# Expert weights in 16 KB runs, with TensorE reading every eighth or fourth column in return

## The chip, the core and the metric

The kernel runs on one core of one Trainium2 chip. Its time is the device time of one execution in microseconds (us); the median of three timed runs stands for the kernel before. Beside the timed runs one execution was profiled, and all rows below come from it. The engines are called TensorE or PE (matrix products, with its weight loads shown as PEld), VectorE or DVE, ScalarE or ACT, GpSimd or POOL and SyncE or SP.

## What is computed

A decoder trunk of two layers works on 512 tokens of 1,024 float32 features. Each layer adds a mixer (gated linear attention, in layer 0 beside differential attention) and then a hierarchical mixture of experts. The change touches the experts alone. There are 16 of them; each token picks one group of four and then two experts of it:

```python
for e in range(N_EXPERTS):
    act = jax.nn.silu(hf @ w_gate[e]) * (hf @ w_up[e])
    y = y + combine[:, e:e + 1] * (act @ w_down[e])
```

`w_gate[e]` and `w_up[e]` are 1024 x 512, `w_down[e]` is 512 x 1024, all float32: 2 MB each, 6 MB for an expert, 96 MB for a layer.

## The kernel before

**One block per expert.** The kernel gathers up to 96 rows of tokens for an expert (CAP = 96), and each of the 16 blocks of a layer does one expert. For gate and up the contraction is over 1,024 features, in 8 steps of 128 (KD = 8); for down it is over 512, in 4 steps of 128. A weight thus lies in SBUF as 128 partitions by 8 runs of 512 values, and the activations have to be transposed, so that the same 128 features lie on the same partitions.

**Which feature lies where.** `load` (L649) writes weight row `k * 128 + p` to partition `p`, run `k`. So step `k` of a product needs features `k * 128` to `k * 128 + 127`, and `rows_T` (L1363) transposes the columns `c * P:(c + 1) * P` of the gathered rows `xg`, eight times 128 columns. `act_T` (L1372) does the same with `act`, four times. In TensorE the rows to be transposed are the stationary side (the weight load), and the identity `ident` is the moving side. The rows of the first expert come in another way: L1343 multiplies the normalized tokens `h` (stationary, 128 columns at a time) with a one-hot matrix, 8 x 4 products, each of two instructions, so 64 a layer.

**Three products for one.** Each weight is split in two parts: ACT copies the high part (`high`, L870), DVE subtracts it from the weight and leaves the low part (`low`, L1824). `three` (L1109 to L1111) multiplies high by high, high by low and low by high. A block has 24 such products of 512 columns for gate, 24 for up and 24 for down.

**What sets the order.** Every engine runs a list written out by hand. On TensorE `block_pe` (L1395) does, for block b, gate of expert b + 1 with `act_T(b)` in its middle, then `rows_T(b + 2)`, then down of b, then up of b + 1. It waits for the low parts (`wait_low`), for the rows (`xgT_ready`) and for the transposed activation (`actT_ready`, set by DVE at L1882). On ACT `block_act` (L1028) and on DVE `block_ve` (L1872) copy and subtract in the same order. Blocks 3 to 12 run in a hardware loop of two blocks, called a pair here. On SP `block_loads` (L682) issues the next load into one of six 16 KB buffers as soon as the product that read that buffer has ended (`taken`), about 24 us before the load's data are split. POOL gathers the rows (L799, L765) by an indirect DMA.

Of the kernel before, what the change touches and what calls it, by code (L numbers as in the profile page):

```python
# [13 lines left out]
P = 128  # L14
# [73 lines left out]
def build(nc, t):  # L88
# [3 lines left out]
    KD = D // P  # L92
# [11 lines left out]
    CAP = 96  # L104
# [133 lines left out]
    with ctx:  # L238
# [275 lines left out]
        def bank(key):  # L514
            return PS[:, bk.uses[key][0], :]
# [72 lines left out]
        def _(sp):  # L588
# [48 lines left out]
            for l in range(NL):  # L637
                n = first_group[l]
                if l == 0:
                    load_heads_params()  # L640
                    for i, (_, c) in enumerate(EVEN):
                        if i == 4:
                            load_late_params(0)
                        if i:
                            load_group(n + i, cols(t["even_w_in"][0], c))
                    for c in range(2):
                        load_group(n + len(EVEN) + c, cols(t["even_w_out"][0], c))

                def load(name, e, dst, done):  # L649

                    src = t["moe_w_" + name][l, bass.ds(e, 1)].rearrange("a (k p) n -> p (a k) n", p=P)
                    if name == "down":
                        dst = dst.rearrange("p (k c) n -> p k (c n)", c=2)
                    sp.dma_start(dst, src).then_inc(done, 16)

                def expert(name, e, p0, par=0):
                    j = place(l, p0, par)
                    load(name, e, ew[j][:], ew_loaded[j])

                def taken(name, b):  # L660

                    bk.wait_full(sp, (name, l), b)
                    sp.sem_inc(group_taken, 1)


                for pos, (name, e, last_use) in enumerate((
                        ("gate", 0, ("out", l, NT - 1)), ("up", 0, ("wo", l, 0, NT - 1)), ("gate", 1, ("wo", l, 1, NT - 1)))):
                    bk.wait_full(sp, last_use)
                    expert(name, e, pos)
                for i in range(NT):  # L670

                    sp.wait_ge(h_ready, NT * (2 * l + 1) + i + 1)
                    sp.dma_start(hbuf[l][i * P:(i + 1) * P, :], h[:, i]).then_inc(h_stored, 16)

                expert("down", 0, 3)
                expert("up", 1, 4)
                sp.wait_ge(h_stored, 16 * NT * (l + 1))
                bk.wait_full(sp, ("route", l))
                bk.wait_full(sp, ("xgT", l))
                expert("gate", 2, 5)  # L680

                def block_loads(b, par, before="down"):  # L682

                    taken(before, b - 1 if before == "down" else b)
                    expert("down", b + 1, DOWN + 3, par)
                    taken("up", b)
                    expert("up", b + 2, UP + 3, par)
                    if not (isinstance(b, int) and b == NE - 3):
                        taken("gate", b + 1)
                        expert("gate", b + 3, GATE + 6, par)  # L690

                block_loads(0, 0, "gate")
                with sp.Fori(0, (NE - 4) // 2) as k:
                    block_loads(k * 2 + 1, 1)
                    block_loads(k * 2 + 2, 0)
                block_loads(NE - 3, 1)
                taken("gate", NE - 2)
                expert("down", NE - 1, LAST)

                sp.wait_ge(eid_ready, l + 1)  # L700
                more = sp.value_load(eid[0:1, 15:16], min_val=0, max_val=NX)
                with sp.If(more > 0):
                    bk.wait_full(sp, ("down", l), NE - 1)
                    with sp.Fori(0, NX) as b:

                        sp.wait_ge(ov_pe[l], b * 4 + 1)
                        sp.sem_inc(group_taken, 1)
                        e = sp.value_load(eid[0:1, bass.ds(b, 1)], min_val=0, max_val=NE - 1)
                        for g, name in enumerate(("gate", "up", "down")):
                            load(name, e, ew[g][:], ov_loaded[l])  # L710
                    sp.wait_ge(ov_pe[l], NX * 4 + 1)
                if l + 1 < NL:
                    n = first_group[1]
                    for g, last_use in enumerate((("up", NE - 2), ("gate", NE - 1))):

                        bk.wait_full(sp, (last_use[0], l), last_use[1])
                        sp.dma_start(raw[(n + g) % 2][:], cols(t["odd_w_in"][0], MIX[1][g][1])
                                     ).then_inc(w_loaded[(n + g) % 2], 16)
                    for i in range(2, len(MIX[1])):
                        if i == 4:  # L720
                            load_late_params(1)
                        load_group(n + i, cols(t["odd_w_in"][0], MIX[1][i][1]))
                    for c in range(2):
                        load_group(n + len(MIX[1]) + c, cols(t["odd_w_out"][0], c))
# [377 lines left out]
        def _(pe):  # L1102
# [23 lines left out]
            for l in range(NL):  # L1126
# [213 lines left out]
                bk.acquire_in_loop(pe, key, 0)  # L1340
                for c in range(KD):
                    for i in range(NT):
                        ins = pe.matmul(PS[:, 4 + c // 4, c % 4 * CAP:(c % 4 + 1) * CAP], h[:, i, c * P:(c + 1) * P],  # L1343
                                        oh0[:, i], start=i == 0, stop=i == NT - 1)
                ins.then_inc(bk.filled(key), 1)

# [10 lines left out]
                def wait_low(pos, b, part):  # L1357
                    if pos < 2:
                        pe.wait_ge(w_lo_first, SPLITS * (2 * l + pos) + part + 1)
                    else:  # L1360
                        pe.wait_ge(w_lo, b * (3 * SPLITS) + low_count(l, pos, part))

                def rows_T(b):  # L1363
                    key = ("xgT", l)
                    pe.wait_ge(gathered, b * 16 + 16 * l * (NE - 1))
                    bk.acquire_in_loop(pe, key, b)
                    for c in range(KD):
                        ins = pe.transpose(PS[:, 4 + c // 4, c % 4 * CAP:(c % 4 + 1) * CAP],
                                           xg[0:CAP, c * P:(c + 1) * P], ident[0:CAP, 0:CAP])
                    ins.then_inc(bk.filled(key), 1)  # L1370

                def act_T(b):  # L1372
                    key = ("actT", l)
                    pe.wait_ge(act_ready, b + (l * NE + 1))
                    bk.acquire_in_loop(pe, key, b)
                    for c in range(DE // P):
                        ins = pe.transpose(bank(key)[:, c * CAP:(c + 1) * CAP], act[0:CAP, c * P:(c + 1) * P],
                                           ident[0:CAP, 0:CAP])
                    ins.then_inc(bk.filled(key), 1)

# [54 lines left out]
                with pe.If(more > 0):  # L1435
# [5 lines left out]
                    with pe.Fori(0, NX) as b:  # L1441
                        pe.wait_ge(ov_gathered[l], b * 16 + 16)
                        for c in range(KD):
                            ins = pe.transpose(PS[:, 4 + c // 4, c % 4 * CAP:(c % 4 + 1) * CAP],
                                               xg[0:CAP, c * P:(c + 1) * P], ident[0:CAP, 0:CAP])
                        ins.then_inc(ov_pe[l], 1)
                        pe.wait_ge(ov_act[l], b * 4 + 1)
                        pe.wait_ge(ov_loaded[l], b * 48 + 48)
                        for g in range(2):
                            for k in range(KD):  # L1450
                                ins = pe.matmul(PS[0:CAP, g, :], xgT[:, k], ew[g][:, k, :], start=k == 0,
                                                stop=k == KD - 1)
                        ins.then_inc(ov_pe[l], 1)
                        pe.wait_ge(ov_ve[l], b + 1)
                        for c in range(DE // P):
                            ins = pe.transpose(PS[:, 6, c * CAP:(c + 1) * CAP], act[0:CAP, c * P:(c + 1) * P],
                                               ident[0:CAP, 0:CAP])
                        ins.then_inc(ov_pe[l], 1)
                        pe.wait_ge(ov_act[l], b * 4 + 3)
                        for c in range(2):  # L1460
                            for k in range(DE // P):
                                ins = pe.matmul(PS[0:CAP, 2 + c, :], actT[:, k], ew[2][:, 2 * k + c, :],
                                                start=k == 0, stop=k == DE // P - 1)
                        ins.then_inc(ov_pe[l], 1)
                        pe.wait_ge(ov_act[l], b * 4 + 4)
# [513 lines left out]
```

## Time and profile before

| | before |
|---|---|
| median of 3 timed runs (lowest, highest) | 1287.82 us (1285.38, 1289.57) |
| profiled execution | 1285.25 us, of that a span of 1283.5 us |
| PE, DVE, ACT busy | 1180.3, 914.7, 674.1 us |
| mean granted clock of TensorE | 0.968 |
| DMA packets, bytes | 129,423, 281.75 MB |
| expert loads | 96 of 2,048 KB |

The expert stretch of layer 0 lies between about 349 and 663 us of the span, that of layer 1 between about 953 and 1267 us. Busy time is a share of all stages together; within the expert stretches it has to be read from windows. A PE record goes on after the engine has taken up the next instruction, so the pace at which instructions follow each other is shorter than the length of one record.

### The profile page before, as it was taken

The numbers are of one execution on the slowest core, as the hardware profiler recorded it, in microseconds if no ns is written. First come the engines' busy times: TensorE is split into PE (matmuls) and PEld (weight loads), VectorE is DVE, ScalarE is ACT, GpSimd is POOL, SyncE is SP. The second block draws the span as 40 slices with busy tenths as digits, with TensorE's granted clock in tenths as the row PEclk, the third lists the DMA queues.
The fourth block names the chain that finished last, engine by engine and source line by source line (L and its number), as shares of the span: only waits on it lengthen the run. The fifth ranks groups of instructions, "written<-read, shape, count | busy, mean of one in ns | idle before, by whom it ended". The sixth has DMA issues, their size and how long they took to land.

```text
span 1283.5 us, 16959 instructions
## 1 busy us (share of the span) xinstructions
PE 1180.3 (92%) x5788; PEld 898.5 (70%) x5788; DVE 914.7 (71%) x1251; ACT 674.1 (53%) x843; POOL 97.3 (8%) x128
## 2 busy tenths in 40 slices
PE   5999879999799999999878999999979999999986
PEld 4776669878776766766646688887876666667663
DVE  4646668656579888888967247646558898888886
ACT  4335651134347778777733242132426777787862
POOL 1120000000010000000030000001001100000003
PEclk9999999999899999999989999999979999999998
DMA  6231110123599999999860240113169999999955
GB/s 221 91 89 66 66 66 1 66 73 125 187 331 363 366 385 390 384 382 384 332 220 1 70 136 15 66 66 131 66 257 303 368 381 381 383 391 385 381 203 209
DMA packets 129423, 281.75 MB, mean 220 GB/s; under 512 B 18945, under 2 KB 19457, under 8 KB 129361
## 3 DMA queue, kind: packets, MB, share of 16 engines
q1 hardware_dynamic: 119680, 246.98, 53.2%
q0 software_dynamic: 5888, 20.97, 5.3%
q10 hardware_dynamic: 3792, 12.98, 2.7%
q8 instruction: 37, 0.61, 0.2%
q14 instruction: 26, 0.21, 0.1%
HBM read 262.05 MB, written 18.87 MB: 219 GB/s over the span
## 4 chain that ended last, share of the span: by engine, by line
PE 57%; DVE 25%; issue 9%; ACT 6%; POOL 1%; DMA 1%; DVEq 1%; ACTq 0%; SPq 0%
PE PS L1109 16%; PE PS L1111 15%; PE PS L1110 15%; DVE expert_w_low L1824 10%; PE PS L1213 4%; DVE group_low L1612 2%; PE PS L1343 2%; ACT weight_high L870 1%; PE PS L1148 1%; DVE xgT_low L1832 1%; DVE act L1845 1%; DVE score_max L1743 1%; DVE G L1502 1%; PE PS L1323 1%; DVE hT_low L1596 1%
## 5 line engine op out<-in xcount | busy, mean ns | idle before, releaser
L1824 DVE TENSOR_TENSOR expert_w_low<-expert_w,weight_high 128x1024 fp32r<-128x1024 f32 x368 | 426.5, 1221 | 75.0 <-ACT weight_high L870 71.3
L870 ACT ACTIVATE weight_high<-expert_w 128x1024 fp32r<-128x1024 f32 x384 | 375.5, 1049 | 69.6 <-PE PS L1111 61.9
L1109 PE MATMUL PS<-weight_high,xgT_high 128*96 128x512 f32 x512 | 204.5, 399 | 2.6 <-DVEq L1834 2.6
L1111 PE MATMUL PS<-weight_high,xgT_low 128*96 128x512 f32 x512 | 203.2, 397 | 0.0
L1110 PE MATMUL PS<-expert_w_low,xgT_high 128*96 128x512 f32 x512 | 202.1, 395 | 0.0
L1109 PE MATMUL PS<-group_high,hT_high 128*128 128x512 f32 x416 | 172.2, 414 | 13.9 <-DVEq L1599 9.5
L1111 PE MATMUL PS<-group_high,hT_low 128*128 128x512 f32 x416 | 165.3, 397 | 0.0
L1110 PE MATMUL PS<-group_low,hT_high 128*128 128x512 f32 x416 | 165.0, 397 | 0.0
L1109 PE MATMUL PS<-weight_high,actT_high 128*96 128x512 f32 x256 | 104.3, 407 | 19.4 <-DVEq L1882 18.9
L1612 DVE TENSOR_TENSOR group_low<-group_w,group_high 128x1024 fp32r<-128x1024 f32 x68 | 80.8, 1223 | 43.4 <-ACT group_high L894 39.5
L1109 PEld LDWEIGHTS PS<-weight_high,xgT_high 128*96 128x96 f32 x512 | 83.3, 163 | 36.0 <-DVEq L1834 2.7
L1111 PEld LDWEIGHTS PS<-weight_high,xgT_low 128*96 128x96 f32 x512 | 83.1, 162 | 36.1
L1110 PEld LDWEIGHTS PS<-expert_w_low,xgT_high 128*96 128x96 f32 x512 | 83.5, 163 | 34.5
L1111 PE MATMUL PS<-weight_high,actT_low 128*96 128x512 f32 x256 | 102.1, 399 | 0.0
L1109 PEld LDWEIGHTS PS<-group_high,hT_high 128*128 128x128 f32 x416 | 80.0, 192 | 31.1 <-DVEq L1599 10.9
L1110 PE MATMUL PS<-expert_w_low,actT_high 128*96 128x512 f32 x256 | 101.5, 396 | 0.0
L1111 PEld LDWEIGHTS PS<-group_high,hT_low 128*128 128x128 f32 x416 | 79.8, 192 | 18.0
L1110 PEld LDWEIGHTS PS<-group_low,hT_high 128*128 128x128 f32 x416 | 80.1, 193 | 15.0
L894 ACT ACTIVATE group_high<-group_w 128x1024 fp32r<-128x1024 f32 x68 | 69.7, 1057 | 27.3 <-PE PS L1111 21.7
L1213 PEld LDWEIGHTS PS<-Q,K 128*128 128x128 f32 x512 | 63.6, 199 | 12.4 <-DVEq L1669 6.5
L1213 PE MATMUL PS<-Q,K 128*128 128x64 f32 (+1 forms) x512 | 63.8, 280 | 8.1 <-DVEq L1669 5.7
L1109 PEld LDWEIGHTS PS<-weight_high,actT_high 128*96 128x96 f32 x256 | 41.8, 163 | 41.0 <-DVEq L1882 16.5
(251 smaller groups left out, 1469.9 us busy)
## 6 DMA issues: line engine op xcount, KB each, us to landing
expert_w<-in_moe_w_gate SPq DMA_DIRECT2D x32, 2048.0 KB, 13.7
expert_w<-in_moe_w_up SPq DMA_DIRECT2D x32, 2048.0 KB, 15.0
expert_w<-in_moe_w_down SPq DMA_DIRECT2D x32, 2048.0 KB, 13.5
group_w<-in_even_w_in SPq DMA_DIRECT2D x6, 2048.0 KB, 7.8
group_w<-in_odd_w_in SPq DMA_DIRECT2D x6, 2048.0 KB, 8.1
y_rows<-yb ACTq DMA_DIRECT2D x30, 384.0 KB, 6.1
group_w<-in_even_w_out SPq DMA_DIRECT2D x2, 2048.0 KB, 7.9
h_rows<-h SPq DMA_DIRECT2D x8, 512.0 KB, 11.3
```

What stands on the lines that cost most here:

```text
L870: act_(hi, w, ACT.Copy).then_inc(w_hi, 1)
L894: act_(hi, w, ACT.Copy).then_inc(g_hi_ready, 1)
L1109: pe.matmul(out, ah, bh, start=first, stop=False)
L1110: pe.matmul(out, ah, bl, start=False, stop=False)
L1111: return pe.matmul(out, al, bh, start=False, stop=final)
L1148: ins = pe.transpose(bank(k)[:, c * P:(c + 1) * P], src[:, i, d:d + P], ident[:])
L1213: ins = pe.matmul(out, K[:, c, cols], q, start=True, stop=True)
L1323: ins = pe.matmul(bank(key)[:, i * NR:(i + 1) * NR], xT[:, k, i * P:(i + 1) * P], rw[:, k, :], start=k == 0, stop=k == KD - 1)
L1343: ins = pe.matmul(PS[:, 4 + c // 4, c % 4 * CAP:(c % 4 + 1) * CAP], h[:, i, c * P:(c + 1) * P], oh0[:, i], start=i == 0, stop=i == NT - 1)
L1502: ins = stt(dst[:, c * dv:(c + 1) * dv], z[:, c * dv:(c + 1) * dv], rstd[:, c:c + 1], outer(c), ALU.mult, ALU.mult)
L1612: tt(lo, w, hi.bitcast(F32), ALU.subtract).then_inc(g_lo_ready, 1)
L1824: tt(lo, w, hi.bitcast(F32), ALU.subtract).then_inc(w_lo, 1)
```

## The change

The weight row `8 * p + k` (gate and up) or `4 * p + k` (down) now goes to partition `p`, step `k`. A partition's 8 or 4 rows are neighbours in memory, so what a partition gets is one run of 16 KB, instead of eight of 2 KB (gate, up) or four of 4 KB (down). The features of step `k` are then `k`, `k + 8`, `k + 16` and so on, and whatever TensorE transposes has to be taken in that order: from `xg` and `h` every eighth column (a step of 32 bytes), from `act` every fourth (16 bytes). The moving side, the places written in PSUM, all waits and the order of the instructions on every engine stay. The products of weights stay as well. Three of the changed lines stand in a branch for experts with more than 96 rows.

```diff
                 def load(name, e, dst, done):
-                    src = t["moe_w_" + name][l, bass.ds(e, 1)].rearrange("a (k p) n -> p (a k) n", p=P)
+                    src = t["moe_w_" + name][l, bass.ds(e, 1)].rearrange("a (p k) n -> p (a k) n", p=P)
                     if name == "down":
                         dst = dst.rearrange("p (k c) n -> p k (c n)", c=2)
...
-                        ins = pe.matmul(PS[:, 4 + c // 4, c % 4 * CAP:(c % 4 + 1) * CAP], h[:, i, c * P:(c + 1) * P],
+                        ins = pe.matmul(PS[:, 4 + c // 4, c % 4 * CAP:(c % 4 + 1) * CAP], h[:, i].rearrange("p (j k) -> p k j", k=KD)[:, c],
                                         oh0[:, i], start=i == 0, stop=i == NT - 1)
...
+                xg_cols = xg[0:CAP].rearrange("p (j k) -> p k j", k=KD)
+                act_cols = act[0:CAP].rearrange("p (j k) -> p k j", k=DE // P)
+
                 def rows_T(b):
...
                         ins = pe.transpose(PS[:, 4 + c // 4, c % 4 * CAP:(c % 4 + 1) * CAP],
-                                           xg[0:CAP, c * P:(c + 1) * P], ident[0:CAP, 0:CAP])
+                                           xg_cols[:, c], ident[0:CAP, 0:CAP])
...
-                        ins = pe.transpose(bank(key)[:, c * CAP:(c + 1) * CAP], act[0:CAP, c * P:(c + 1) * P],
+                        ins = pe.transpose(bank(key)[:, c * CAP:(c + 1) * CAP], act_cols[:, c],
                                            ident[0:CAP, 0:CAP])
```

## Rows read from the trace of the kernel before

**Rows 1.** Chain that ended last, by engine, whole span.
```profile
PE 57%; DVE 25%; issue 9%; ACT 6%; POOL 1%; DMA 1%; DVEq 1%; ACTq 0%; SPq 0%
```

**Rows 2.** One pair: us; PE, PEld, DVE, ACT, POOL busy; clock; DMA share, GB/s.
```profile
497.20:533.50 36.30, 35.72 (x169) 25.26 (x168) 31.64 (x31) 28.60 (x32) 2.22 (x4) 1.00 1.04 386
```

**Rows 3.** Waits (us, times, longest): 424 to 606, last row 372 to 424.
```profile
ACT weight_high L870 <- PE PS L1111: 21.4, 20, 1.6
...
PE PS L1109 <- DVEq L1882: 2.3, 2, 1.6
```

**Rows 4.** SP and ACT in order; landing of L654's loads, 497 to 534.
```profile
498.30 0.37 SPq L654 DMA_DIRECT2D expert_w<-in_moe_w_down  x1
...
522.23 2.01 ACT L870 ACTIVATE weight_high<-expert_w 128x1024 fp32r<-128x1024 f32 x2 [0.84 <-PE PS L1111]
...
DMA to landing us min/median/max: 14.4/15.4/15.9
```

**Rows 5.** PEld and PE, 509 to 511: start, us, what, idle before.
```profile
509.13 0.87 PEld L1368 LDWEIGHTS PS<-ident,xg 96*128 96x128 f32 x8
509.36 0.82 PE L1368 MATMUL PS<-ident,xg 96*128 96x96 f32 x8
510.76 0.46 PE L1109 MATMUL PS<-weight_high,actT_high 128*96 128x512 f32 x1 [0.58 <-DVEq L1882]
```

**Rows 6.** Records of L1368 and L1343: ns min/median/max, first and last start.
```profile
L1368 PEld LDWEIGHTS PS<-ident,xg x240: 137/140/143, 371.1 to 1223.3; 96*128 96x128 f32 x120
L1343 PEld LDWEIGHTS PS<-first_onehot,h x128: 192/192/333, 349.2 to 962.8; 128*128 128x128 f32 x128
L1343 PE MATMUL PS<-first_onehot,h x128: 274/275/498, 349.2 to 962.8; 128*128 128x96 f32 x128
```

**Rows 7.** Two stretches, instructions of L1343 alone: us, PE, PEld, clock, DMA.
```profile
349.00:353.00 4.00, 3.77 (x18) 3.80 (x19) 0.50 1.01 411
355.00:358.50 3.50, 3.50 (x33) 3.50 (x33) 1.00 1.04 396
```

**Rows 8.** DVE records of L1781, L1782 and L1693.
```profile
L1781 DVE TENSOR_TENSOR r_ge<-r_ge,earlier x2: 491/491/491, 342.1 to 946.1; 128x320 f32<-128x320 f32 x2
L1782 DVE TENSOR_TENSOR r_dif<-r_ge x2: 720/721/722, 342.6 to 946.7; 128x320 f32<-128x320 f32 x2
L1693 DVE TENSOR_TENSOR K<-K,C x4: 685/686/689, 201.3 to 782.3; 128x512 f32<-128x512 f32 x4
```

**Rows 9.** PE records of L1213 at two of its levels, from 774 and 806.
```profile
L1213 PE MATMUL PS<-Q,K x16: 220/273/274, 774.0 to 775.7; 128*128 128x64 f32 x16
L1213 PE MATMUL PS<-Q,K x16: 217/275/275, 806.7 to 808.3; 128*128 128x64 f32 x16
```

**Rows 10.** Chain in order of time, pieces of the three changed lines: start, us.
```profile
349.23 9.80 PE PS L1343 x64
371.51 0.68 PE PS L1368 x8
416.33 0.33 PE PS L1377 x4
...
597.53 0.33 PE PS L1377 x4
```

**Rows 11.** Costliest groups, DVE's subtractions: busy us, mean ns, idle before.
```profile
L1824 DVE TENSOR_TENSOR expert_w_low<-expert_w,weight_high 128x1024 fp32r<-128x1024 f32 x368 | 426.5, 1221 | 75.0 <-ACT weight_high L870 71.3
L1612 DVE TENSOR_TENSOR group_low<-group_w,group_high 128x1024 fp32r<-128x1024 f32 x68 | 80.8, 1223 | 43.4 <-ACT group_high L894 39.5
```

**Rows 12.** DMA queues: packets, MB, share of 16 engines.
```profile
q1 hardware_dynamic: 119680, 246.98, 53.2%
q8 instruction: 37, 0.61, 0.2%
```

**Rows 13.** POOL in order, and landing of L799's gathers.
```profile
362.32 1.41 POOL L799 DMA_INDIRECT xg<-h_rows,idx  x1 [22.66 <-DVEq L1918]
DMA to landing us min/median/max: 7.0/7.2/7.4
```

More of the change, by code:

```diff
@@ L1444, in _ @@
                             ins = pe.transpose(PS[:, 4 + c // 4, c % 4 * CAP:(c % 4 + 1) * CAP],
-                                               xg[0:CAP, c * P:(c + 1) * P], ident[0:CAP, 0:CAP])
+                                               xg_cols[:, c], ident[0:CAP, 0:CAP])
                         ins.then_inc(ov_pe[l], 1)
@@ L1455, in _ @@
                         for c in range(DE // P):
-                            ins = pe.transpose(PS[:, 6, c * CAP:(c + 1) * CAP], act[0:CAP, c * P:(c + 1) * P],
+                            ins = pe.transpose(PS[:, 6, c * CAP:(c + 1) * CAP], act_cols[:, c],
                                                ident[0:CAP, 0:CAP])
```

## The prediction

> **What bounds the kernel now.** I read the chain of waits by engine first. It gives PE 57% of the span and DVE 25%, and DMA 1% [rows 1]. The change touches only the two expert stretches, so I then read the busy time of each engine there. In a steady pair of experts (36.3 us; the loop body holds two) PE is busy 35.72 us, DVE 31.64 and ACT 28.60, with the clock granted in full. The 16 DMA engines are busy at 1.04 of the time and move 386 GB/s [rows 2]. So two things look full there, PE and the DMA engines, and the question is which one is waited for.
>
> The list of waits over 424 to 606 us answers it: ACT's copies into the high part of a weight, the only readers that a load releases directly, wait for PE 20 times (21.4 us), and no row names an expert load [rows 3]. A load shows the same from the other side. The "down" load issued at 498.30 belongs to an ACT copy that begins at 522.23, and the loads of this stretch land 14.4 to 15.9 us after their issue, so it is there about 8 us early [rows 4]. PE's own wait is 0.58 us a pair, in front of the "down" products [rows 5]. That is all the slack PE has.
>
> **The change part by part.** No instruction comes, goes or changes place, and no wait is added. Three things differ.
>
> *The loads.* Each 2,048 KB load of a gate or an up now comes as 1,024 pieces of 2 KB, of a down as 512 of 4 KB; after the change as 128 pieces of 16 KB. I take 0 for this part: nobody waits for a load, and what would become earlier is covered by the 8 us above. The end on the losing side is a rival below.
>
> *The transposes.* Each block transposes 8 times 128 columns of xg and 4 times 128 columns of act. The columns are the stationary side, so it is the weight load that now reads every eighth or fourth column. The moving side is still the identity and the output still packed. Today's pace comes from the groups on the chain: four take 0.33 us, 82 ns each, and eight 0.68 [rows 10]. The group's first load begins 0.23 us ahead of its first pass, beside the last 512-column product [rows 5].
>
> What a load takes of this I get from the one-hot products of L1343, whose loads have 128 columns as well and whose moving side has the same 96. At full clock 33 records of 275 ns [rows 6] touch 3.5 us [rows 7], one every (3.5 + 0.275) / 33 = 114 ns. As 96 moving columns can pass in 82, I take it that the load sets this pace. Its record is 192 ns [rows 6], 78 ns longer than the pace. The transposes' load record is 140 ns [rows 6], which leaves 62 ns, less than the pace of 82: their loads are hidden under the moving pass, with 20 ns to spare.
>
> No row shows TensorE loading spaced columns. The nearest row is on DVE: L1782 subtracts a table of 320 elements whose second input steps by four elements (16 bytes), and takes 721 ns where L1781, the same size and both inputs packed, takes 491 [rows 8]. That is 230 / 320 = 0.72 ns more per element. A packed element costs (1223 - 491) / (1024 - 320) = 1.04 ns, by L1612. A step of two costs DVE nothing more: L1693, 512 elements of which every second is read, takes 686 ns, and packed it would be 491 + 192 x 1.04 = 691 [rows 8, 11]. TensorE's own spaced row is of that harmless kind: in the first level of L1213 (774 us) the moving side takes every second column, and it shows 273 ns against 275 where runs are eight long (807 us) [rows 9]. So it does not speak for a step of four or eight.
>
> The Trainium skill (SBUF — State Buffer, Specifications (TRN2)) says that a read needs two hits in one 16-byte line for full bandwidth, and that each step to a new line costs. The DVE rows agree with it on both sides of two hits; no run here shows it for TensorE. By that rule the sum below stands; by L1213 alone it would be zero.
>
> I take the DVE row's extra, since it is the only row with one element used out of four: 128 x 0.72 = 92 ns a load. The bounds are 0 (a spaced read of the same 128 columns can save nothing, as the moving pass sets the pace) and DVE's whole time per such element: 1.04 + 0.72 = 1.76 ns, or 225 ns a load.
>
> With 62 + 92 = 154 ns a load, the pace becomes 154 ns, 72 more. The first load of a group stays hidden, so a block pays 7 + 3 = 10 of these, a pair 20 x 0.072 = 1.44 us. PE's idle 0.58 us goes first, so a pair gets 0.86 us longer, and by then PE is the bound throughout. From the act transposes at 416.33 us to those at 597.53 there are 5 pairs a layer [rows 10]: 4.3 us. Ahead of them the chain holds 8 xg and 4 act transposes (10 paces, 0.72 us), and at the end 4 act transposes (0.22) [rows 10]. In the two blocks between 372 and 416 us PE waits 2.3 us for DVE [rows 3], more than the 2 x 0.72 that they get, and I take the last blocks behind 606 to be covered likewise. A layer: 5.2 us, both 10.5.
>
> *The first expert's products.* L1343 has 64 products a layer, all on the chain, 9.80 us [rows 10]. 18 of them touch the 3.77 us from 349.23 to 353, at half clock (granted 0.50, the 1.2 GHz level): 213 ns each [rows 7]. From 9.80 = 0.213 c + 0.114 (64 - c) follow 25 at half and 39 at full clock. The load sets their pace, so at full clock they pay all 92 ns: 3.6 us a layer, 7.2 in both. At half clock a column is read every 213 / 128 = 1.66 ns, about as slowly as DVE reads a spaced one; I count nothing (if the extra came on top, 25 x 0.092 = 2.3 us a layer).
>
> Sum: 10.5 + 7.2 = 17.7 us. The profiled execution took 1285.25 us (span 1283.5), which gives 1303.0; it lies 2.6 us under the median of 1287.82, so I forecast 1305 for the median after.
>
> At the upper bound, 225 ns a load: a pace 143 ns longer, a pair 2.86 - 0.58 = 2.28 us, 11.4 a layer, with 1.43 + 0.43 at the ends and 0.6 that PE's waits of the first blocks no longer cover; the products 39 x 0.111 + 25 x 0.012 = 4.6. Together 18.5 a layer, 36.9, and at the median 1324.7.
>
> **The rivals.**
> *The spaced columns cost nothing that shows.* Either TensorE reads them at full rate, or its loads get at most 20 ns longer and stay under the moving pass. Then the time is 1285.25 plus 0 to 2, at the median 1288 (1285 to 1291), no change. For it: L1213, and the 20 ns of cover. Against it: DVE's 721 against 491. It decides where the extra is under 0.16 ns a column.
>
> *The whole spaced-read time.* TensorE's reads fall to DVE's pace of 1.76 ns a column: the 1324.7 above. For it: by the 62 ns above TensorE reads a packed column in 0.48 ns against DVE's 1.04, so a limit by reads would weigh more. Against it: the same row fits a fixed extra as well.
>
> *Faster, because the loads were a hidden bound.* The DMA engines are at 1.04 and larger pieces would thin that. The most there is to win is PE's wait, 0.58 us x 5 x 2 = 5.8 us, and only if DVE and ACT, which end that wait, were slowed by the traffic: 1282. Against it: DVE's subtraction takes 1221 ns in the expert stretch and 1223 in the projections outside it [rows 11].
>
> *The pieces of 16 KB are slow.* The only ones in this trace are those of q8, the instructions: 37 in 0.2% of 16 engines' span, 41 us, so 1.1 us each, about 240 GB/s on 16 engines [rows 12]. The stretch needs 386; a pair would take 36.3 x 386 / 240 = 58 us, and some 300 us would be added. Their destination is another, and 2 KB pieces reach 386, so this is unlikely; it decides only where the loads fall under about 350 GB/s. A small form: layer 0's first row gather is issued at 362.32 and lands 7.0 to 7.4 us later, by 369.7, and its transposes start at 371.51 [rows 10, 13]. If its rows queue behind larger pieces by more than 1.8 us, PE waits there, 2 us a layer at most.
>
> **How the numbers follow.** The forecast (an extra of about 0.72 ns a column; own range 1293 to 1316) 0.36, no cost that shows 0.35, the whole spaced-read time 0.17, slow pieces 0.05, faster 0.07. About 0.3%, 4 us, is what a measurement of this kernel can tell from no change. The no-cost case goes to "same" but for a little, the forecast and the two dear cases to "slower": faster 0.08, same 0.36, slower 0.56. The range reaches down to the no-cost case, 1284, and up to the full spaced read, 1326; outside are the faster case, slow pieces and a little more at the top, under 0.2.
>
> **What would show it.** In the profile after: load records of L1368 and L1377 at 230 ns instead of 140 (230 to 300 and still longer: the upper bound; up to 160: no cost), groups of four at 0.55 us on the chain instead of 0.33, L1343 at 284 ns a load and 13.4 us on the chain. PE's wait before "down" goes from the steady pairs, and a pair takes 37.2 us. The queue of the loads drops from 119,680 packets by 32 x (1,024 + 1,024 + 512) and gains 96 x 128, to about 50,000 [rows 12], and landing gets shorter without moving anything. A wait of ACT for an expert load, or a pair as long as now with longer records, would make this wrong.

## The result, and the profile after

Three runs of the changed kernel took 1303.90 to 1305.88 us, with a median of 1304.48, against 1287.82 before: 16.7 us longer, a ratio of 1.0133 with a 95% interval of 1.0104 to 1.0163 (13.4 to 21.0 us). The profiled execution has a span of 1304.1 us, 20.6 more than before. Of these, 4.2 us lie ahead of the first changed instruction: L1343 starts at 353.46 us instead of 349.23, though TensorE has the same list of work up to there. This start varies between executions: two kernels below that keep the old loads have it at 353.37 and 351.92 us, one that has only the new loads at 347.72.

TensorE's share of the chain that ended last went from 57 to 61% [rows 1]:

```profile
PE 61%; DVE 21%; issue 9%; ACT 5%; DMA 1%; POOL 1%; DVEq 1%; ACTq 0%; POOLq 0%; SPq 0%
```

One steady pair (the columns of [rows 2]), the waits of five pairs (434.7 to 616.7 us), and PE around the transposes of xg (as [rows 5]). L1371 and L1380 are the transposes of xg and act, L1368 and L1377 before; L1885 was L1882. Three dots mark lines left out.

```profile
508.20:544.70 36.50, 36.21 (x170) 26.06 (x169) 31.76 (x31) 28.56 (x33) 2.22 (x4) 1.00 1.01 387
...
ACT weight_high L870 <- PE PS L1111: 21.0, 20, 1.5
...
PE PS L1109 <- DVEq L1885: 1.1, 4, 0.3
...
520.61 1.02 PE L1371 MATMUL PS<-ident,xg 96*128 96x96 f32 x8
...
521.93 0.47 PE L1109 MATMUL PS<-weight_high,actT_high 128*96 128x512 f32 x1 [0.29 <-DVEq L1885]
```

Before, PE's wait over five pairs (424 to 606 us) was this:

```profile
PE PS L1109 <- DVEq L1882: 2.6, 5, 0.6
```

The pair is 0.2 us longer, where I had expected 0.86. PE's wait in front of "down" went from 0.58 to 0.29 us in this pair, and from 2.6 to 1.1 us over five; it is not gone. The records of the changed lines (as [rows 6]):

```profile
L1371 PEld LDWEIGHTS PS<-ident,xg x240: 186/205/209, 381.6 to 1244.5; 96*128 96x128 f32 x120
L1380 PEld LDWEIGHTS PS<-ident,act x128: 195/217/225, 388.5 to 1279.8; 96*128 96x128 f32 x128
L1343 PEld LDWEIGHTS PS<-first_onehot,h x128: 312/334/340, 353.4 to 981.2; 128*128 128x128 f32 x128
L1343 PE MATMUL PS<-first_onehot,h x128: 442/443/525, 353.5 to 981.3; 128*128 128x96 f32 x128
```

The chain (as [rows 10]) shows where the time went:

```profile
353.46 15.54 PE PS L1343 x64
369.00 2.43 PE PS L1353 x16
...
382.01 0.88 PE PS L1371 x8
...
427.03 0.44 PE PS L1380 x4
...
609.08 0.44 PE PS L1380 x4
```

L1343 grew from 9.80 to 15.54 us, 5.74 more (5.70 in layer 1, from 9.84 to 15.54). From the first transposes of xg to the last of the loop's act transposes it takes 609.08 - 382.01 = 227.07 us, before 597.53 - 371.51 = 226.02 [rows 10]: 1.05 more. The windows of L1343 alone (as [rows 7]), and then all engines just behind it:

```profile
353.40:357.00 3.60, 3.54 (x15) 3.57 (x16) 0.50 1.04 424
357.00:369.10 12.10, 12.00 (x51) 11.76 (x50) 0.50 0.50 214
...
371.80:375.20 3.40, 3.30 (x8) 2.28 (x9) 3.31 (x3) 0.00 (x0) 1.41 (x1) 0.50 1.00 429
375.40:382.00 6.60, 6.60 (x31) 4.65 (x30) 5.30 (x17) 2.56 (x3) 0.00 (x0) 1.00 0.47 144
```

All 64 products (counted as instructions, two for each product) now run at half clock (granted 0.50, the 1.2 GHz level), one every (15.54 - 0.44) / 63 = 240 ns. Before, by the prediction's count, 25 ran at half and 39 at full clock [rows 7]. The clock rises only among the first gate products, between 375.2 and 375.4 us. So there were two suspects for one stretch: the spaced read, and the clock.

The loads did as forecast: 50,048 packets [rows 12], and a landing some 3 us shorter in this stretch (12.5 us against 15.4 [rows 4]), for which nobody waits.

```profile
q1 hardware_dynamic: 50048, 246.98, 50.1%
...
DMA to landing us min/median/max: 11.8/12.5/13.8
```

### The profile page after: what moved, and what is told of

Same layout as the page of the kernel before. It is cut to its first block, busy times and chain, and to the rows that moved or that the text cites. A ratio compares the mean times of both kernels' runs of the same rounds, so it can differ in the third digit from the quotient of the medians.

```text
span 1304.1 us, 16959 instructions
## 1 busy us (share of the span) xinstructions
PE 1206.6 (93%) x5788; PEld 930.6 (71%) x5788; DVE 916.0 (70%) x1251; ACT 673.1 (52%) x843; POOL 100.8 (8%) x128
## 3 DMA queue, kind: packets, MB, share of 16 engines
q1 hardware_dynamic: 50048, 246.98, 50.1%
## 4 chain that ended last, share of the span: by engine, by line
PE 61%; DVE 21%; issue 9%; ACT 5%; DMA 1%; POOL 1%; DVEq 1%; ACTq 0%; POOLq 0%; SPq 0%
PE PS L1109 17%; PE PS L1111 16%; PE PS L1110 16%; DVE expert_w_low L1827 7%; PE PS L1213 4%; PE PS L1343 2%; DVE group_low L1615 2%; PE PS L1148 1%; ACT weight_high L870 1%; PE PS L1323 1%; DVE hT_low L1599 1%; DVE score_max L1746 1%; DVE G L1505 1%; DVE x_sb L1559 1%; DVE act L1848 1%
## 5 line engine op out<-in xcount | busy, mean ns | idle before, releaser
L1111 PEld LDWEIGHTS PS<-weight_high,xgT_low 128*96 128x96 f32 x512 | 83.3, 163 | 36.5
L1213 PEld LDWEIGHTS PS<-Q,K 128*128 128x128 f32 x512 | 63.6, 199 | 12.4 <-DVEq L1672 6.5
L1213 PE MATMUL PS<-Q,K 128*128 128x64 f32 (+1 forms) x512 | 63.8, 280 | 8.1 <-DVEq L1672 5.6
```

The lines of the kernel that those rows point to most:

```text
L1111: return pe.matmul(out, al, bh, start=False, stop=final)
L1213: ins = pe.matmul(out, K[:, c, cols], q, start=True, stop=True)
```

## The experiments

**The theories.** A: the clock is the cause; the spaced products are a little slower, TensorE's clock therefore stays at half, and that makes L1343 dear. B: the terms of the prediction hold, transposes 10.5 us and products 7.2. C: the larger pieces of the loads cost part of it. Theory D, a price of the weight load itself, came up after the runs on the clock.

**One part at a time.** Three kernels make one part of the change each (edits shortened to the expressions that change).

```diff
# loads alone
-  src = t["moe_w_" + name][l, bass.ds(e, 1)].rearrange("a (k p) n -> p (a k) n", p=P)
+  src = t["moe_w_" + name][l, bass.ds(e, 1)].rearrange("a (p k) n -> p (a k) n", p=P)
# transposes alone (xg and act)
-  xg[0:CAP, c * P:(c + 1) * P]
+  xg_cols[:, c]
# first products alone
-  h[:, i, c * P:(c + 1) * P]
+  h[:, i].rearrange("p (j k) -> p k j", k=KD)[:, c]
```

> Only the loads come in 16 KB runs; TensorE reads packed columns as in the kernel before (so the products pair the wrong features, and the output is not the reference's). Theory A (the cost sits in the first expert's products, which now run at half clock): no difference, 1284 to 1291 us. Theory B (the terms of the prediction, transposes 10.5 and products 7.2): no difference as well. Theory C (the larger pieces cost part of the 16.7 us, as the y_rows transfers land after 8.5 us instead of 6.1 and the row gathers share the queues): 2 to 8 us longer.

> Only the transposes of xg and act take every eighth and fourth column; loads and the first expert's products as before (the output is not the reference's). Theory A: the pace of a transpose goes from 82 to 111 to 120 ns, a pair has 20 of them more, about 0.66 us against PE's idle 0.58 us, so 2 to 5 us longer in all. Theory B: 10.5 us longer (pace 154 ns). Theory C: 2 to 5 as in A, with the rest in the loads.

> Only the products of L1343 take every eighth column of h (the output is not the reference's). Theory A: 64 products at half clock and 238 ns each, 15.4 us instead of 9.8 on the chain, and half a microsecond behind them: 11 to 14 us longer in both layers, and the granted clock at one half for about 30 us a layer from before L1343 to the gate products. Theory B: 7.2 us longer, with 25 products at half clock and 39 at full clock. Theory C: under 10 us.

| part alone | median us | ratio to before (95%) | us more |
|---|---|---|---|
| loads | 1288.33 | 1.0003 (0.9991 to 1.0014) | 0.4 (-1.2 to 1.8) |
| transposes | 1290.43 | 1.0021 (1.0007 to 1.0035) | 2.7 (0.9 to 4.5) |
| first products | 1299.56 | 1.0089 (1.0075 to 1.0103) | 11.5 (9.7 to 13.3) |

The kernel before had a median of 1287.69 in these runs; the last column is the ratio times this. The three parts add up to 14.6 us, within the interval of the whole change. C falls: the loads cost nothing that can be told from zero. B falls in both terms. The chain of the second kernel, and then of the third, shows the same two sizes as the changed kernel. Between the act transposes at both ends of the five pairs lie 602.62 - 420.60 = 182.02 us (181.20 before [rows 10], 609.08 - 427.03 = 182.05 in the changed kernel), and L1343 takes 15.53 us.

```profile
420.60 0.45 PE PS L1380 x4
...
602.62 0.44 PE PS L1380 x4
```

```profile
353.37 15.53 PE PS L1343 x64
```

**Which step costs.** The transposes of xg are made in four pairs, at steps of 1, 2, 4 and 8 elements; L1343 reads with a step of 2 in layer 0 and of 4 in layer 1. (One execution; only the edit of L1343 is shown, shortened.)

```diff
-  h[:, i, c * P:(c + 1) * P]
+  h[:, i].rearrange("p (j k) -> p k j", k=s)[:, c % s, c // s * P:(c // s + 1) * P]   # s = 2 << l % 2
```

> Loads as before. Of the eight transposes of xg two each read columns with a step of 1, 2, 4 and 8 (4, 8, 16 and 32 bytes apart), on lines of their own; L1343 reads h with a step of 2 in layer 0 and of 4 in layer 1 (the output is not the reference's). If what counts is how many wanted elements share 16 bytes: weight loads of 140 ns at steps 1 and 2 and of 205 to 217 at 4 and 8; L1343 in layer 0 as in the kernel before (9.8 us on the chain, clock rising within it), in layer 1 as after (15.4 us, half clock throughout). If the cost grows with every step: about 140, 160, 180, 205, and both layers of L1343 dearer than before.

The load records of the transposes, at steps 1, 2, 4 and 8 (ns min/median/max), the first pairs at steps 2 and 8 on the chain, and then L1343 alone in its windows, layer 0 (two stretches) and layer 1, with layer 1's piece of the chain:

```profile
L1368 PEld LDWEIGHTS PS<-ident,xg x60: 137/142/143, 375.3 to 1235.3; 96*128 96x128 f32 x60
...
L1370 PEld LDWEIGHTS PS<-ident,xg x60: 196/208/221, 375.6 to 1235.5; 96*128 96x128 f32 x60
...
L1372 PEld LDWEIGHTS PS<-ident,xg x60: 217/217/218, 375.9 to 1235.8; 96*128 96x128 f32 x60
...
L1374 PEld LDWEIGHTS PS<-ident,xg x60: 204/206/210, 376.1 to 1236.0; 96*128 96x128 f32 x60
...
375.88 0.24 PE PS L1370 x2
...
376.36 0.24 PE PS L1374 x2
...
351.90:357.00 5.10, 5.08 (x25) 5.10 (x26) 0.52 1.03 418
357.00:361.90 4.90, 4.84 (x42) 4.67 (x40) 1.00 1.04 394
959.00:966.00 7.00, 6.98 (x30) 7.00 (x31) 0.50 1.01 392
...
959.02 15.22 PE PS L1343 x64
```

The two kinds of instruction answer differently. For the transposes both expectations failed: a step of two already has the long record, and 4 and 8 are no longer than it. The chain says the same: a pair takes 0.17 us packed and 0.24 at each of the steps 2, 4 and 8. For the products the first held: at a step of 2 L1343 is as fast as packed (5.08 + 4.84 = 9.92 us, the clock up for the second half), at a step of 4 one passes every (15.22 - 0.44) / 63 = 235 ns, the clock stays at half, and the layer takes 15.22 us. A record tells less than it seems to: in the changed kernel the transposes' records got longer by 65 to 77 ns, but the pace of the groups on the chain only by 0.44 / 4 - 0.33 / 4 = 28 ns.

**Is it the clock?** If it were, keeping the clock up would mend the changed kernel. The kernel before has three idle stretches of TensorE around there (PE in order, the idle time in brackets):

```profile
345.27 0.72 PE L1333 MATMUL PS<-r_M,tri_before 128*128 128x80 f32 x2 [4.52 <-DVEq L1791]
...
349.23 9.78 PE L1343 MATMUL PS<-first_onehot,h 128*128 128x96 f32 x64 [1.64 <-DVEq L1811]
...
361.59 0.71 PE L1109 MATMUL PS<-weight_high,xgT_high 128*96 128x512 f32 x1 [1.28 <-DVEq L1834]
```

Both kernels, before and after, got throwaway products of the identity by ones put there, into a PSUM bank that is free:

```diff
+  def busy(n):
+      for _ in range(n):
+          pe.matmul(PS[:, 7, 0:P], ident[:], ones[:], start=True, stop=True)
+  busy(12)      # behind the last router product
   key = ("rank", l)
...
+  busy(6)       # ahead of L1343
   key = ("xgT", l)
...
+  busy(4)       # ahead of the first gate product
   pe.wait_ge(xgT_ready, l * NE + 1)
```

> The kernel before, plus products of identity by ones into a free PSUM bank where TensorE idles around the first expert: 12 after the last router product (idle 4.5 us there), 6 ahead of L1343 (idle 1.6 us), 4 ahead of the first gate product (idle 1.3 us). Theory A (the clock decides what the first products cost): the clock rises before L1343, its 64 products go at about 114 ns, 7.3 us on the chain instead of 9.8, and the first gate products at 0.23 us instead of 0.43: 2.5 to 5 us a layer, 1278 to 1283 us in all. Theory B (L1343 costs what its reads cost): 0 to 2 us longer.

> The changed kernel plus the same products in the idle time. It tells what a spaced weight load of L1343 costs at full clock. Theory A: the clock is up when L1343 begins, the 64 products go at 115 to 125 ns, about 7.7 us on the chain instead of 15.5, and the time falls by 15 to 20 us to 1284 to 1290. Theory B (the spaced read takes about 92 ns a load more at any clock): 206 ns each, 13.2 us on the chain, 1298 to 1302. If spaced loads themselves pull the clock down, it falls within L1343 and the time stays over 1296.

> As the first of these with 18, 7 and 5 products. Theory A: the same clock, so no further gain; if the 18 end after the mask r_M is ready, up to 1 us a layer is lost again: 1278 to 1285.

In the kernel before, this worked: 1280.93 us against 1287.74, ratio 0.9938 (0.9918 to 0.9958), faster than both kernels. With 18, 7 and 5 products it was the same, 1280.59 (0.9931 to 0.9959). In its windows (all engines) the clock is in full from 346.4 us on and stays so, and in the chain L1343, which is L1349 there, takes 7.37 us instead of 9.80, one every (7.37 - 0.275) / 63 = 113 ns:

```profile
346.40:351.00 4.60, 4.02 (x33) 3.64 (x32) 3.70 (x17) 0.42 (x2) 0.00 (x0) 1.00 1.03 418
351.00:359.00 8.00, 7.68 (x71) 7.71 (x71) 4.27 (x19) 0.28 (x1) 0.00 (x0) 1.00 1.02 404
...
351.32 7.37 PE PS L1349 x64
```

In the changed kernel it brought nothing: 1306.1 us, ratio 1.0145 (1.0128 to 1.0162), where the change alone has 1.0133. The windows of L1349 alone, and its piece of the chain, decide between the theories:

```profile
346.90:349.00 2.10, 2.06 (x9) 2.09 (x9) 1.00 1.13 476
349.00:352.00 3.00, 3.00 (x14) 3.00 (x14) 0.52 1.00 418
352.00:362.00 10.00, 10.00 (x43) 10.00 (x43) 0.50 0.54 228
...
346.94 15.52 PE PS L1349 x64
```

The clock was at full speed (1.00, the 2.4 GHz level) when the spaced products began, and the ninth of them begins within 2.06 us, the tenth does not: one every 229 to 257 ns. The whole row takes 15.52 us, 239 ns each, as in the changed kernel (15.54), where all of it ran at half clock. The price is the same at both levels, so the clock is not its cause and theory A falls. It went the other way round: the clock fell to half by about 349.1 us (an estimate from the 0.52 over 349 to 352), 2.2 us into an unbroken row of these products, where the packed ones after the same throwaway products kept it. B's 206 ns at any clock was the right kind of cause with too small a number.

**What a spaced weight load costs, by itself.** Theory D says that the load itself takes about 1.86 ns a column (238 ns for 128) from a step of four on. It left open why the transposes escape it, and the run has two rivals for that: R1, because they have 96 partitions, and R2, because they are transposes. The edit is shortened; the run is a single execution.

```diff
+  def cols_of(s, c, r=P, n=P):
+      return h[0:r, 0:2].rearrange("p i n -> p (i n)").rearrange("p (j k) -> p k j", k=s)[:, c, 0:n]
+  between()     # 24 products of ident by ones
+  for c in range(8):
+      pe.matmul(PS[:, 7, 0:CAP], cols_of(8, c), oh0[:, 0], start=True, stop=True)
   # the same with s = 1, 2, 4, 16, with n = 64, with r = CAP, and as pe.transpose
```

> The kernel before with ten groups of eight products or transposes put ahead of L1343, each on a line of its own, into a free PSUM bank, with packed products of identity by ones between the groups (the time is longer by them and says nothing). All read the normalized tokens h as the stationary side. Theory D (the weight load itself takes 1.86 ns a column from a step of four on, at either clock): products with 128 partitions at steps 1, 2, 4, 8 and 16 pass every 112, 118, 235, 238 and 238 ns or more, and 64 columns at step 8 in half of 238. Why a transpose of xg at step 8 passes in 111 ns: rival R1, it has 96 partitions: then products with 96 partitions at step 8 take about 115, and transposes with 128 partitions 238; rival R2, it is a transpose, which loads its columns another way: then products with 96 partitions take 238 and transposes with 128 partitions about 120. Theory A (the clock makes the price): at full clock all groups pass in 112 to 125 ns.

PE in order, layer 0 (start, us of the group, line, shapes). Eight products are 16 instructions, eight transposes are 8. The groups are products at steps 1, 2, 4, 8 and 16; at step 8 with 64 columns; at step 8 with 96 partitions; then transposes at step 8 with 128 and with 96 partitions, and packed. Below them the lengths of a single record at steps 1 and 8:

```profile
359.46 1.92 PE L1349 MATMUL PS<-first_onehot,h 128*128 128x96 f32 x16
...
366.60 2.02 PE L1352 MATMUL PS<-first_onehot,h 128*128 128x96 f32 x16
...
373.85 3.87 PE L1355 MATMUL PS<-first_onehot,h 128*128 128x96 f32 x16
...
382.94 3.95 PE L1358 MATMUL PS<-first_onehot,h 128*128 128x96 f32 x16
...
392.11 3.62 PE L1361 MATMUL PS<-first_onehot,h 128*128 128x96 f32 x16
...
401.04 2.16 PE L1364 MATMUL PS<-first_onehot,h 128*64 128x96 f32 x16
...
408.60 3.95 PE L1367 MATMUL PS<-first_onehot,h 96*128 96x96 f32 x16
...
417.77 1.04 PE L1370 MATMUL PS<-ident,h 128*128 128x128 f32 x8
...
424.01 1.02 PE L1373 MATMUL PS<-ident,h 96*128 96x96 f32 x8
...
430.25 1.04 PE L1376 MATMUL PS<-ident,h 128*128 128x128 f32 x8
...
L1349 PE MATMUL PS<-first_onehot,h x32: 248/275/275, 359.5 to 1046.9; 128*128 128x96 f32 x32
...
L1358 PE MATMUL PS<-first_onehot,h x32: 369/402/403, 382.9 to 1073.8; 128*128 128x96 f32 x32
...
382.90:386.80 3.90, 3.90 (x19) 3.90 (x19) 0.00 (x0) 0.00 (x0) 0.00 (x0) 1.00 0.00 0
```

A group of n instructions is as long as n - 1 paces and one record, so an instruction of a product passes at step 1 every (1.92 - 0.28) / 15 = 0.110 us, at step 2 every 0.116, at 4 every 0.232, at 8 every 0.237, at 16 every 0.216. With 64 columns it is 0.125, about half; with 96 partitions 0.237, as with 128. The last row, a window over the group at step 8, has the clock in full, no other engine and no transfer at work: the price is the load's own. The transposes pass every 0.110 us at step 8 with 128 partitions and 128 moving columns, just as packed; with 96 of both every 0.107, where packed ones pass every 82 ns in the kernel [rows 10]. So a transpose is not free of the step either; with 128 moving columns its longer load does not show. But it pays far less than a product: R2 holds and R1 falls, it is the kind of instruction, not the partitions. D holds but at 16, where it is a little cheaper than at 8. Why a transpose pays so little was not tried and stays open.

The Trainium skill (SBUF — State Buffer, Specifications (TRN2)) asks for two hits in a 16-byte line. For the products the runs agree on both sides: two elements per 16 bytes, 0.116 us; one, 0.232. For the transposes they do not: a pair takes 0.24 us with two elements per 16 bytes and with one.

## Why the prediction came out near, and where its steps failed

The forecast was 1305 us and the median 1304.48. That this is so near is luck: one term was some 8 us too large, another 4 us too small, and a cost of nearly 2 us had no term.

**The loads, 0 us:** held, 0.4 us (-1.2 to 1.8) alone. The packets and the shorter landing came as said, and moved nothing.

**The transposes, 10.5 us:** this term was too large. The step that failed is the pace, 154 ns, made of 62 ns and 92 more: both were taken from other instructions, the 62 from packed products and the 92 from DVE. The chain gives 0.44 / 4 = 110 ns, and 0.88 / 8 = 110, against 82 packed [rows 10]; the extra is 28 ns, not 72. The sum in the trace is 1.05 us in layer 0 and 1.09 in layer 1, 2.1 in both, and 2.7 (0.9 to 4.5) timed alone. Also the way through PE's wait was not as told: the pair gets 2 x (0.88 - 0.68) + 2 x (0.44 - 0.33) = 0.62 us more of transposes by the chain (PE's busy time grows by 0.49), about the whole wait of 0.58, but the wait gives up only half of itself, and PE is not yet the bound throughout. The wait stands behind the act transposes that became longer; that this keeps it alive was only argued, not tried.

**The first products, 7.2 us:** this term was too small: 5.74 us in layer 0, 11.4 in both, and 11.5 (9.7 to 13.3) timed alone. The step that failed is the extra of 92 ns a load, DVE's 0.72 ns a column. Measured are 237 ns at full clock against 110 packed, some 127 more, so nearer was the upper bound, DVE's whole time per such element (1.76 ns; here 1.86), the rival with 225 ns a load. That the two engines' times are so alike was not tried for a common cause. With the measured 240 ns the 39 products at full clock pay 240 - 114 = 126 ns, 4.9 us, and the 25 at half clock 240 - 213 = 27 ns, 0.7 us: 5.6, close to the measured growth. The count of nothing at half clock failed by these 27 ns. The rival's own 4.6 us a layer was nearer than the forecast's 3.6 for this term alone; for the transposes it would have been further off than the forecast.

**The clock:** I took it that 39 products would still run at full clock. None did. In L1343 this cost nothing, since a spaced product takes the same time at both levels. Behind it, it did, and the forecast had no term for that. The 16 small products of L1353, now at half clock, take 2.43 us on the chain, and the first gate product begins 2.90 us after L1343's end instead of 2.56; of the gate products 8 begin at half clock, where before, in 361.50 to 364.60, it was 7:

```profile
361.50:364.60 3.10, 3.01 (x7) 2.06 (x8) 3.02 (x3) 0.00 (x0) 1.41 (x1) 0.51 1.01 359
```

From the start of L1343 to the first transposes of xg it takes 382.01 - 353.46 = 28.55 us, before 22.28 [rows 10]: 6.27 more, of which L1343 itself is 5.74 and this half clock 0.5. In layer 1 it is 995.50 - 966.21 = 29.29 us, before 975.62 - 953.30 = 22.32: 6.97 more, of which 5.70 and 1.3, with 12 gate products at half clock instead of 7. The kernel with the first products alone has 6.2 and 6.6 more over the same stretch. How many gate products run at half clock differs between executions (6 to 8 in the two kernels that have only the new loads or only the new transposes), so the 1.3 us are those of this one.

**The signs:** the load records of 205 and 217 ns lay between the marks that I had set for no cost (160) and for the forecast (230), and the records said little of the pace. A group of four came to 0.44 us instead of 0.55, L1343 to 334 ns a load and 15.54 us instead of 284 and 13.4, the pair to 36.5 us instead of 37.2. The sign of being wrong, a pair as long as now with longer records, nearly came true: the pair grew by 0.2 us. The other rivals fell: no cost by the first products, faster and slow pieces by the loads alone. Of the small form, the late gather, nothing is left: the 6.27 us above are L1343 and the half clock, and on the chain the transposes of xg follow the gate products without a wait.

## What to carry to other kernels

Before an operand is read with a step, ask which kind of instruction reads it: here a step of four or more doubled the time that an instruction of a float32 product takes, by its weight load (110 to some 235 ns), while transposes went from 82 to 110 ns and the loop hid most of that. So of the two the transposes are the place for a spaced read. Larger pieces in a transfer gained nothing here (0.4 us, -1.2 to 1.8), where no engine waits for the load. And where a chain runs through TensorE behind an idle stretch, throwaway products in the idle time are worth trying: they took 0.6% off the kernel before.

## What was not expected of the hardware

A float32 product whose weight load finds one wanted element in 16 bytes passed in the same time at half and at full clock (240 and 237 ns for 128 columns), while packed ones went from 213 to 113. That a load goes by columns and not by partitions is also what the Trainium skill says (TensorE: Matmul & The Clock Gate, LDWEIGHTS (loading the stationary operand)); here 96 and 128 partitions both showed 237 ns, and 64 columns 125. And TensorE's clock fell within a row of 64 such instructions, in both layers, though the engine never stood still: with the same throwaway products ahead, packed products kept the full clock and spaced ones lost it. A row of 16 of them, 3.9 us between packed ones, ran at the full clock throughout. What makes the clock fall stays open.
